# A two-layer transformer trunk: lower weight halves of the convolution mixer by accumulating DMAs, taps moved between two engines, and two orders changed

### Which function is being tuned?

```python
z = h @ w_in
a_val, a_gate, u, v = jnp.split(z, [CA, 2 * CA, 2 * CA + CB], axis=-1)
a = a_val * jax.nn.sigmoid(a_gate)
a = causal_depthwise_conv(a, conv_w, conv_b)          # 31 taps, 512 channels
a = jax.nn.silu(layer_norm(a, ln_a_g, ln_a_b))
v = layer_norm(v.reshape(bsz, s, GB, DB), ln_v_g, ln_v_b)
v = v.reshape(bsz, s // CHUNK, CHUNK, GB, DB)
w_s = jnp.where(causal[None], sp_w, 0)
v = jnp.einsum("gts,bcsgd->bctgd", w_s, v) + sp_b.T[:, :, None]
b_out = u * v.reshape(bsz, s, CB)
return jnp.concatenate([a, b_out], axis=-1) @ w_out
```

### What does the change do?

For seven chunks (2 to 6, 8, 9) ScalarE writes the negated upper half into `w_lo`, and a DMA issued by GpSimd adds the weight to it. TensorE takes such a chunk (chunks 8 and 9 aside) in three passes, the lower halves last. TensorE keeps 20 taps of the fourth tile, all after the spatial mixing, and VectorE takes the other 11. In the output projection the sums over y stand between other tiles. In a step of the feed-forward blocks VectorE makes W11's lower half ahead of the gate's scaling, and GpSimd's sum for T2 waits for that half. b's two halves lie where x's upper half lay. The diff, cut to its core:

```diff
+ADDED = (2, 3, 4, 5, 6, 8, 9)
+
 PE_TILE = CT - 1
-EARLY = 16
-TAPS_AT = [10, 10, 8, 26, 11, 3, 2, 1]
+PE_TAPS = 20
+TAPS_AT = [10, 9, 9, 2, 23, 2, 7, 2]
+TAPS_IN_GATE = [0, 2, 2, 3]
...
+        def lower_ready(engine, c):
+
+            if c in ADDED:
+                engine.wait_ge(w_lo_added[c % 2], 16 * sum(1 for other in ADDED if other <= c and other % 2 == c % 2))
+            else:
+                engine.wait_ge(w_lo_made, sum(1 for other in range(c + 1) if other not in ADDED))
...
-                    sp.wait_ge(w_lo_made, c - 1)
+                    lower_ready(sp, c - 2)
...
+            def pair_added(c, banks):
+
+                slot = slot_of(c)
+                pe.wait_ge(w_hi_made, c + 1)
+                for part in range(3):
+                    if part == 2:
+                        lower_ready(pe, c)
+                    for k in range(DT):
+                        for n in range(2):
+                            w = tile(slot, n * DT + k)[1 if part == 2 else 0]
+                            mm = pe.matmul(ps[:, banks[n], :], w, (xg_lo if part == 1 else xg_hi)[:, k, :],
+                                           start=(part == 0 and k == 0), stop=(part == 2 and k == DT - 1), skip_group_check=True)
+                mm.then_inc(w_used, 1)
...
-            v_chunk(slot_of(c0 + 4), 0, 4, False).then_inc(w_used, 1)
-
-            def convolve_diagonal(bank, diags, first):
-
-                taps = diags[0].shape[1]
-                for n in range(taps):
-                    k = first + n
-                    mm = three(pe, ps[:, bank, :], diags[0][:, n, :], diags[1][:, n, :], a_pad_hi[:, k:k + S],
-                               a_pad_lo[:, k:k + S], start=(n == 0), stop=(n == taps - 1))
-                mm.then_inc(taps_summed, 1)
-
-            pe.wait_ge(diags_made, 2)
-            pe.wait_ge(a_pad_lo_made, 1)
-            convolve_diagonal(1, diags_early, 0)
-            pe.wait_ge(w_lo_made, c0 + 6)
-            v_chunk(slot_of(c0 + 5), 4, 4, True).then_inc(w_used, 1)
+            v_added(c0 + 4, 0, 4)
+            v_added(c0 + 5, 4, 4)
+            pe.wait_ge(a_val_scaled, CT)
             pe.wait_ge(sp_ready, 1)
             pe.matmul(ps[:, 2, :], ones[:, :], sp_rows[:, :, :].rearrange("p g t -> p (g t)"), start=True,
                       stop=True).then_inc(sp_summed, 1)
-            pe.wait_ge(a_val_scaled, CT)
-            pe.wait_ge(taps_copied, 1)
             pe.wait_ge(turned_out, 2)
-            for i in range(2):
-                pe.wait_ge(w_lo_made, c0 + 7 + i)
-                if i == 1:
-                    pe.wait_ge(sp_shift_made, 1)
-                pair_chunk(slot_of(c0 + 6 + i), (2 * i, 2 * i + 1))
+            pair_added(c0 + 6, (0, 1))
+            lower_ready(pe, c0 + 7)
+            pe.wait_ge(sp_shift_made, 1)
+            pair_chunk(slot_of(c0 + 7), (2, 3))
...
-            convolve_diagonal(3, diags_late, EARLY)
+            pe.wait_ge(a_pad_lo_made, 1)
+            for k in range(PE_TAPS):
+                mm = three(pe, ps[:, 3, :], diags[0][:, k, :], diags[1][:, k, :], a_pad_hi[:, k:k + S],
+                           a_pad_lo[:, k:k + S], start=(k == 0), stop=(k == PE_TAPS - 1))
+            mm.then_inc(taps_summed, 1)
...
+            for m in range(3):
+                pe.wait_ge(u_scaled, m + 1)
+                mix_tile(0, m)
+            pe.wait_ge(b_made, GB)
+            mix_tile(1, 0)
+            sum_rows(lambda i: y[:, i, :], lambda k: pe.wait_ge(conv_made, k + 1) if k < PE_TILE
+                     else pe.wait_ge(late_added, 1)).then_inc(y_mean_sum, 1)
+            mix_tile(0, 3)
+            pe.wait_ge(y_centred, CT)
+            sum_rows(lambda i: v_cen[:, i].rearrange("p g c -> p (g c)"),
+                     lambda k: pe.wait_ge(y_squared, k + 1)).then_inc(y_var_sum, 1)
+            mix_tile(1, 1)
+            mix_tile(1, 2)
+            pe.wait_ge(y_std_made, 1)
+            mix_tile(1, 3)
...
+            def negate(c):
+
+                slot = slot_of(c)
+                act.wait_ge(w_hi_made, c + 1)
+                act.activation(w_lo_c[:, slot, :], w_hi_c[:, slot, :].bitcast(F32), ACT.Copy,
+                               scale=-1.0).then_inc(w_neg_made, 1)
...
             split_static(c0 + 2)
+            negate(c0 + 2)
+            act.activation(taps_hi[:, :], taps[:, PE_TILE:TAPS * CT:CT], ACT.Copy).then_inc(taps_hi_made, 1)
             sigmoid(1)
-            act.activation(taps_hi[:, :], taps[:, PE_TILE:TAPS * CT:CT], ACT.Copy).then_inc(taps_hi_made, 1)
             split_static(c0 + 3)
+            negate(c0 + 3)
             act.wait_ge(taps_hi_made, 1)
-            diagonals(diags_early[0], taps_hi, 0, 0, EARLY).then_inc(diags_made, 1)
+            diagonals(diags[0], taps_hi, 0, PE_TAPS // 2)
             split_static(c0 + 4)
+            sigmoid(2)
+            negate(c0 + 4)
             act.wait_ge(taps_lo_made, 1)
-            diagonals(diags_early[1], taps_lo, 0, 0, EARLY // 2)
-            sigmoid(2)
-            diagonals(diags_early[1], taps_lo, 0, EARLY // 2, EARLY).then_inc(diags_made, 1)
+            diagonals(diags[1], taps_lo, 0, PE_TAPS // 2)
+            split_static(c0 + 5)
             sigmoid(3)
+            negate(c0 + 5)
+            act.wait_ge(turned, DT + 2)
+            act.activation(sp_rows[:, :, :], ps[:, 0, :].rearrange("p (g t) -> p g t", g=GB), ACT.Copy).then_inc(turned_out, 1)
             act.wait_ge(a_made, 1)
             act.activation(a_pad_hi[:, :], a_pad[:, PE_TILE, :], ACT.Copy).then_inc(a_pad_hi_made, 1)
-            split_static(c0 + 5)
-            act.wait_ge(turned, DT + 2)
-            act.activation(sp_rows[:, :, :], ps[:, 0, :].rearrange("p (g t) -> p g t", g=GB), ACT.Copy).then_inc(turned_out, 1)
-            diagonals(diags_late[0], taps_hi, EARLY, 0, TAPS - EARLY).then_inc(diags_made, 1)
-            diagonals(diags_late[1], taps_lo, EARLY, 0, TAPS - EARLY).then_inc(diags_made, 1)
+            diagonals(diags[0], taps_hi, PE_TAPS // 2, PE_TAPS)
             split_static(c0 + 6)
-            act.wait_ge(taps_summed, 1)
-            act.activation(y[:, PE_TILE, :], ps[:, 1, :], ACT.Identity,
-                           bias=params[:, ROW_CONV_B + PE_TILE:ROW_CONV_B + PE_TILE + 1]).then_inc(taps_copied, 1)
+            negate(c0 + 6)
+            diagonals(diags[1], taps_lo, PE_TAPS // 2, PE_TAPS)
...
                 c12(n, step)
+                lo(n, step.next(), W11)
                 scale_gate(n, step)
-                lo(n, step.next(), W11)
                 c21(n, step)
...
+                convolve(TAPS_IN_GATE[i], *range(min(i, PE_TILE)))
...
             gate_pair(0)
-            split_static(c0 + 2)
             convolve(TAPS_AT[0], 0)
             gate_pair(1)
-            split_static(c0 + 3)
             dve.wait_ge(taps_hi_made, 1)
             dve.tensor_tensor(taps_lo[:, :], taps[:, PE_TILE:TAPS * CT:CT], taps_hi[:, :].bitcast(F32),
                               ALU.subtract).then_inc(taps_lo_made, 1)
             convolve(TAPS_AT[1], 0, 1)
             gate_pair(2)
-            split_static(c0 + 4)
             convolve(TAPS_AT[2], 0, 1, 2)
             gate_pair(3)
+            convolve(TAPS_AT[3], 0, 1, 2)
             dve.wait_ge(a_pad_hi_made, 1)
             dve.tensor_tensor(a_pad_lo[:, :], a_pad[:, PE_TILE, :], a_pad_hi[:, :].bitcast(F32),
                               ALU.subtract).then_inc(a_pad_lo_made, 1)
-            split_static(c0 + 5)
-            convolve(TAPS_AT[3], 0, 1, 2)
-            split_static(c0 + 6)
             convolve(TAPS_AT[4], 0, 1, 2)
...
-                convolve(TAPS_AT[7], 0, 1, 2)
                 dve.wait_ge(v_n_hi_made, t + 1)
                 dve.tensor_tensor(v_n_lo[:, t, :], v_cen[:, t].rearrange("p g c -> p (g c)"),
                                   v_n_hi[:, t, :].bitcast(F32), ALU.subtract).then_inc(v_n_lo_made, 1)
-            split_static(c0 + 8)
+            convolve(TAPS_AT[7], 0, 1, 2)
...
-            split_static(c0 + 9)
-            dve.wait_ge(taps_summed, 2)
-            dve.wait_ge(taps_copied, 1)
+            convolve(2 * TAPS - taken[0] - taken[1], 0, 1)
+            convolve(TAPS * CT - sum(taken), 2, PE_TILE)
+            dve.wait_ge(taps_summed, 1)
+            dve.wait_ge(dve_step, last[PE_TILE])
             dve.tensor_tensor(y[:, PE_TILE, :], ps[:, 3, :], y[:, PE_TILE, :], ALU.add).then_inc(late_added, 1)
-            convolve(TAPS * PE_TILE - sum(taken), 0, 1, 2)
...
-                pool.wait_ge(item_lo_made, step.count(ITEMS, n * FFN_ITEMS + T1 + 1))
+                pool.wait_ge(item_lo_made, step.count(ITEMS, n * FFN_ITEMS + W11 + 1))
...
+            def add_lower(*chunks):
+
+                for c in chunks:
+                    pool.wait_ge(w_neg_made, ADDED.index(c) + 1)
+                    pool.dma_start(w_lo_c[:, slot_of(c), :], stage_c[:, slot_of(c), :].bitcast(F32R),
+                                   accum_op=ALU.add).then_inc(w_lo_added[c % 2], 16)
+
+            add_lower(2, 3, 4, 5)
...
```

(113 more changed lines are left out.)

### What did one profiled run look like?

The page is one execution under the profiler, slowest core; times in us unless marked ns, Lnnn a source line. Parts: engine busy times, 40 slices in busy tenths (PEclk is TensorE's granted clock), DMA queues, the critical chain, the costliest instruction groups (busy, mean ns, idle before and its releaser), DMA issues.

```text
span 1875.1 us, 29407 instructions
## 1 busy us (share of the span) xinstructions
PE 1834.6 (98%) x11801; PEld 1644.6 (88%) x11801; DVE 1413.6 (75%) x1309; ACT 916.7 (49%) x1110; POOL 489.2 (26%) x383
## 2 busy tenths in 40 slices
PE   6999999999999999999999999999999999999998
PEld 6999988887789999888999988888888889999886
DVE  7789876589888888765798885654766698988753
ACT  6455543355275555444545453435555475454442
POOL 3343302200023443001443310321333233432021
PEclk8999999999999999999999999999999999999999
DMA  8787632232268886436787732232111287776321
GB/s 226 182 221 179 172 122 90 75 94 67 80 152 185 214 183 168 130 101 132 185 202 189 190 124 90 79 96 62 46 45 45 68 182 191 189 190 158 112 90 45
DMA packets 228826, 250.94 MB, mean 134 GB/s; under 512 B 7844, under 2 KB 196336, under 8 KB 228224
## 3 DMA queue, kind: packets, MB, share of 16 engines
q1 hardware_dynamic: 179232, 195.58, 33.4%
q0 software_dynamic: 49392, 54.08, 18.5%
q10 hardware_dynamic: 112, 0.03, 0.0%
HBM read 241.27 MB, written 2.10 MB: 130 GB/s over the span
## 4 chain that ended last, share of the span: by engine, by line
PE 81%; DVE 10%; issue 4%; ACT 2%; POOL 2%; DMA 1%; DVEq 0%; ACTq 0%; POOLq 0%
PE ps L604 36%; PE ps L400 13%; PE ps L401 13%; PE ps L402 13%; DVE y L1833 2%; DVE w_lo L1540 2%; PE ps L933 2%; PE ps L912 1%; PE ps L918 1%; DVE rinv L1530 1%; DVE w_lo L1511 1%; POOL chain L2163 1%; DVE hid L1593 1%; ACT w_hi L1035 1%; DMA hid<-hid 0%
## 5 line engine op out<-in xcount | busy, mean ns | idle before, releaser
L1540 DVE TENSOR_TENSOR w_lo<-stage,w_hi 128x1024 fp32r<-128x1024 f32 x264 | 384.2, 1467 | 31.4 <-ACT w_hi L1073 31.0
L604 PE MATMUL ps<-xs_hi,w_hi 128*128 128x256 f32 x2464 | 339.9, 279 | 11.8 <-ACT w_hi L1073 10.2
L604 PE MATMUL ps<-xs_hi,w_lo 128*128 128x256 f32 x2464 | 338.6, 279 | 6.8 <-DVE w_lo L1540 6.7
L604 PE MATMUL ps<-xs_lo,w_hi 128*128 128x256 f32 x2464 | 338.2, 279 | 2.8 <-DVE xs_lo L1751 2.2
L604 PEld LDWEIGHTS ps<-xs_hi,w_hi 128*128 128x128 f32 x2464 | 309.2, 189 | 15.0 <-issue 14.7
L604 PEld LDWEIGHTS ps<-xs_hi,w_lo 128*128 128x128 f32 x2464 | 308.3, 189 | 8.2 <-DVE w_lo L1540 8.2
L604 PEld LDWEIGHTS ps<-xs_lo,w_hi 128*128 128x128 f32 x2464 | 308.2, 188 | 3.8 <-DVE xs_lo L1751 2.8
L400 PE MATMUL ps<-xs_hi,w_hi 128*128 128x512 f32 x704 | 278.4, 395 | 0.0
L401 PE MATMUL ps<-xs_lo,w_hi 128*128 128x512 f32 x704 | 278.2, 395 | 0.0
L402 PE MATMUL ps<-xs_hi,w_lo 128*128 128x512 f32 x704 | 278.2, 395 | 0.0
L1673 DVE TENSOR_TENSOR xs_lo<-hid,xs_hi 128x1024 fp32r<-128x1024 f32 x88 | 110.5, 1256 | 177.5 <-ACT xs_hi L1192 177.4
(11 more groups left out here) (241 smaller groups left out, 2736.6 us busy)
## 6 DMA issues: line engine op xcount, KB each, us to landing
stage<-in_w_ffn_up_dram SPq DMA_DIRECT2D x88, 512.0 KB, 4.5
stage<-in_w_ffn_gate_dram SPq DMA_DIRECT2D x88, 512.0 KB, 5.2
stage<-in_w_ffn_down_dram SPq DMA_DIRECT2D x88, 512.0 KB, 3.8
chain<-in_w_ffn_gate_dram POOLq DMA_DIRECT2D x47, 512.0 KB, 6.2
stage<-in_w_ffn_gate_dram POOLq DMA_DIRECT2D x44, 512.0 KB, 8.3
chain<-in_w_ffn_up_dram SPq DMA_DIRECT2D x43, 512.0 KB, 7.1
stage<-in_w_qkv_dram SPq DMA_DIRECT2D x24, 512.0 KB, 4.8
stage<-in_w_in_ab_dram SPq DMA_DIRECT2D x16, 512.0 KB, 4.6
```

Of the source, the lines that this page charges most:

```text
L604: mm = pe.matmul(ps[:, bank + BANK_OF[item], t * HS:(t + 1) * HS], w[:, slot, (2 * k + t) * P:(2 * k + t + 1) * P], xs[:, PART_OF[item], k ...
L1540: dve.tensor_tensor(w_lo[:, slot, :], src, w_hi[:, slot, :].bitcast(F32), ALU.subtract).then_inc(item_lo_made, 1)
```

### How fast was the old version?

| | before |
|---|---|
| median of three runs | 1869.03 us (1867.5 to 1880.59) |
| profiled execution | 1876.87 us, span 1875.1 us |
| TensorE busy | 1834.6 us, 98% |
| VectorE / ScalarE / GpSimd busy | 75% / 49% / 26% |
| mean granted clock of TensorE | 0.994 |
| mixer, 372 to 532 us | TensorE 155.3, VectorE 134.5, ScalarE 72.8 us busy |
| lower half of a 1 MB chunk on VectorE (L1511) | 2.28 us |
| accumulating DMA between two parts of hid (L2168, L2173), issue to landing | 7.8 / 8.7 / 9.9 us, least, median, most |
| mean sum over y ends, variance sum ends, last a_lo ends | 499.7, 508.7, 519.9 us |
| seven weight items per feed-forward step | 18.3 us from step to step |

### What was predicted before the run?

TensorE was taken to bound both places changed, the mixer and the feed-forward blocks. From 1869 us, 12 us off in the mixer and 5.6 in the blocks gave 1851.4; with 0.6 for small new waits, 1852 us, range 1845 to 1861.

### Did it help?

About level: a run takes 0.4% less time than it did.

| | before | after |
|---|---|---|
| median of twenty runs | 1873.32 us (1865.79 to 1885.96) | 1865.25 us (1858.11 to 1876.16) |
| ratio | | 0.996, 95% interval 0.9944 to 0.9976 |
| profiled execution | 1876.87 us, span 1875.1 us | 1858.11 us, span 1856.3 us |

The change takes 7.5 us off (0.4% of 1873), not 17.6. Of the 13 us between the forecast time, 1852 us, and the measured 1865, 9 to 10 are the change's; the other 4 lie in the starting point, which three runs had put at 1869 and twenty put at 1873. The two profiled executions differ by 18.8 us, more than twice that: they are single draws. How much of it belongs to the change is read stage by stage.

A forecast was written before the change was run, and what follows sets the result against it.

The forecast's parts named there:

- The step on the order itself: Feed-forward blocks: W11's lower half before the gate's scaling ends a 1.7 us TensorE wait per block; 5.6 us off.
- The mixer's terms: Convolution to output projection: y complete 9.6 us earlier, and 2.5 us off the way to a_lo; together 12 us.
- Eleven taps less on TensorE: Convolution: 11 taps of three matmuls each leave TensorE for VectorE, 33 x 0.233 = 7.7 us off the path.
- the end of the 2.3 us wait for sp_shift: Mixer: VectorE shrinks by about 8 us, so v's statistics are no longer late and this TensorE wait ends.
- The sum over the squares one tile sooner: Output projection: variance sum behind one tile, not two; 2.5 of a tile's 2.8 us shortens the way to a_lo.
- the strongest way to slower: Lower halves by DMA: accumulations take 15 us, not 9, seven chunks wait some 5 us each; 1886 us; slower 0.05.
- small new waits: Allowance of 0.6 us added to the sum of 1851.4 us, not tied to a place.

The follow-up runs named there:

- the mixer's part alone: The whole change without its two feed-forward edits (W11's lower half before the gate's scaling, T2's sum waiting for it), against the kernel before: ratio 0.9926, 13.9 us off.

### Why was the prediction wrong?

The forecast was 17.6 us less in the sum, 1852 us, in a range of 1845 to 1861; measured were 1865.25 us beside 1873.32, 7.5 us less. The direction was right; the gain forecast was more than twice the measured one. Some 4 us of the 13 between 1852 and 1865 come from the starting point, 1869 us by three runs and 1873 by twenty, and 9 to 10 from the change.

**The main cause is a wait that the sum left out.** T1, W11, T3 and T2 are four of the weight items that a step of a feed-forward block multiplies by. In these blocks the change does two things: VectorE makes W11's lower half ahead of the gate's scaling, and GpSimd's sum for T2 waits for that half and no longer for T1's, which is made earlier. The forecast priced the first and gave the second nothing, without a reason. With the sum put back to T1's half alone, the kernel was at 0.9904 of before, 18.0 us less; as changed it is at 0.996. So this wait costs some 10 us where the new order stands (4.5 us with the old one). Nearly all of it is one sum per block, that of step 2: with that one of ten put back, the ratio was 0.991, 16.9 us less. Step 1's put back alone gave nothing that could be told (0.9964). The two feed-forward edits alone, on the kernel before, cost 5.8 us (1.0031), where the forecast had 5.6 us off.

**How it costs.** In step 2 of each block, between T1's and W11's lower halves, stand the reciprocal of the rms, 3.35 us, and a gate scaling. The sum started at 68.3 us in the first block, just ahead of T3's lower half, which TensorE was about to need. Both read SBUF with two inputs: that lower half took 3.43 us in place of 1.22, TensorE waited 1.14 us for it and 0.9 us for what came behind it, where it waited 0.4 us in all with the sum early. The distance between the block's first two products of hid (VectorE's product of gate and up part, one per step) went from 14.0 to 16.2 us, four times 2.2 = 9 us. With the sum under the reciprocal, which has one input, it took 2.38 us, and nothing was slowed. The Trainium skill, page "SBUF — State Buffer", section "Who interferes with whom", says that a VectorE instruction with two SBUF inputs and a GpSimd one that reads SBUF hold one lock in turn, and that the later one stands still until the first is done; these rows agree, since the half that began at 69.3 us ended 1.1 us after the sum did at 71.7. The sum itself took 3.39 us in place of 2.38, and began while VectorE's product of hid, with two inputs, ran until 69.4. That the two engines slow each other is in the rows; that a lock is the reason, no run separates from other ways of sharing.

**The step on the order itself was right in kind and too large.** Four waits of 1.7 us for W11's lower half behind the gate's scaling were to lose 5.6 us in all. With T1's wait kept, a block not disturbed took 177.0 us against 178.0, four times 1.0 us, and the timed ratio went from 0.9926 (the mixer's part alone) to 0.9904, 4.1 us. Their intervals overlap, so the size rests on the traces. A wait of 0.5 us a block was left at the same place, where the forecast left 0.3, and the block as a whole gained 1.0 and not 1.4. The forecast also missed why the scaling took 2.9 us: GpSimd's sum ran beside it. With the sum later and the old order kept, the scaling took 1.22 us and the wait of 1.7 us was gone as well. So the order gains only where the sum is early; in the change as made it gains nothing that was measured (0.995 with the old order, 0.996 with the new).

**The mixer's terms held, and a term that the forecast lacked made it better.** 12 us were forecast; with the feed-forward edits undone the kernel took 13.9 us less, and the traces show the stage 13.7 us shorter. Eleven taps less on TensorE, 7.7 us, and the end of the 2.3 us wait for sp_shift, which VectorE makes from v's statistics, were to bring y forward by 9.6 us (the two add up to 10.0; the forecast doesn't say where 0.4 went): y was centred from 489.5 and not 499.8 us, 10.5 us with the 0.2 us later start of the stage. The sum over the squares one tile sooner was to give 2.5 us: from the centring to the reciprocal behind that sum it is 7.2 us and was 9.7. But TensorE could not gain all of it, since its waits for a_lo, the lower half of a that the output projection needs, were 2.4 us in all before and 0.7 us after, 1.7 less. Yet the whole way from the centring on is 3.2 us shorter. The clock gave the rest: before, behind those waits, TensorE's granted clock was 0.50, the level of 1.2 GHz, and six matmuls took 2.8 us in place of 1.4; after, it stayed at 1.00. These 1.4 us were in no term of the forecast; that they came to its help was luck. VectorE kept pace, since seven lower halves of 2.28 us left it against eleven taps of 0.67 to 0.73.

**The accumulating DMAs did not hurt.** The seven DMAs that make lower halves by adding the weight to the negated upper half were given 8 to 10 us and, in the strongest way to slower, 15. They landed in 7.0 to 8.8 us and TensorE never waited for one; of the 0.6 us allowed for small new waits the mixer used none. That way to 1886 us did not happen.

The account by timed ratios, taking the edits in this order: mixer 13.9 us off, order 4.1 off, later sum 10.5 on, 7.5 off. It must close, since each term is a difference of two measured times. Taken the other way round, the later sum costs 4.5 us and the order 1.9 on top. The traces are the independent check: mixer 13.7 off, four undisturbed blocks 6.0 on, 7.7 off.

**The two profiled executions would have misled.** They differ by 18.8 us, close to the forecast of 17.6, and that is chance. The mixer is 13.7 us shorter, and two feed-forward blocks that ran at 19.8 us a step in the execution of before and not in that of after make another 10; they hide the 6.0 us that the change costs in the four blocks.

### What carries over to other kernels?

Price every edit of a diff that moves a semaphore, also one that seems to go with another; look at what stands between the old and the new signal in each unrolled step, and not in the loop's body alone, since the costliest place was the one step where a reciprocal stood between. Here GpSimd's sum, which reads SBUF, cost nothing beside a reciprocal with one input, and cost most beside an instruction with two inputs that TensorE waited for. When the gain is under 1%, compare two traces stage by stage with markers, and put aside stages whose speed differs between executions of one kernel.

### What did the runs show of the hardware that was not expected?

- **TensorE's rate in the same loop differs without a change of its granted clock.** Later steps of a feed-forward block took 19.0 us, and in some blocks 19.8, with the same instructions. A step has 168 matmuls (seven items of 24), so that is one per 0.113 or per 0.118 us. (The 17.7 to 18.3 us between the first products of hid are not such a rate: in the first block TensorE already started a matmul every 0.113 us there.) Two windows of the same execution show a full clock. Columns: window, its length, busy time and count of TensorE, of its weight loads, of VectorE, ScalarE and GpSimd, then granted clock, DMA share, GB/s. The kernel before, first block, at 19.0 us a step:

```profile
160.00:220.00 60.00, 60.00 (x532) 60.00 (x531) 53.30 (x45) 30.29 (x34) 23.91 (x13) 1.00 0.76 186
```

  The same execution, third block, at 19.8 us a step:

```profile
1015.00:1075.00 60.00, 60.00 (x512) 60.00 (x511) 49.52 (x43) 29.17 (x33) 22.36 (x12) 1.00 0.77 186
```

  532 against 512 matmuls in 60 us, with no wait and the same traffic. What sets the rate wasn't tried. Such blocks, 3 to 5 us longer each, came in five of the eight kernels profiled, in different blocks: in the kernel before (182.9 and 182.8 us against 178.0), in the kernel with the mixer's part alone, in the one with the feed-forward edits alone, and in both kernels with one step's wait put back (181.9 and 182.2 against 177.0 with step 2's). So they don't go with one edit.

- **Short waits can be followed by the low clock.** In the kernel before, waits of 1.80, 0.17 and 0.40 us for a_lo were followed by 2.8 us at a granted clock of 0.50, the level of 1.2 GHz. In the profile of the kernel before with the two feed-forward edits alone, the wait of 2.29 us for sp_shift was followed by 3 us of the low clock too, and the mixer took 170.6 us in place of 169.0; in the kernel before, the same wait of 2.28 us was not.

- **An accumulating DMA of 1 MB within SBUF landed in 7.0 to 8.8 us** while the core loaded weights, at 0.86 us of GpSimd's time to issue, and no matmul waited for one. With 1.9 us of ScalarE for the negated half it replaces 2.28 us of VectorE.
